# One fill unit behind the last level of a chunked recurrence instead of ahead of the first, and the state stage's exponentials in another order

**Profiler page.** The page is one execution under the profiler, slowest core; times in us unless marked ns, Lnnn a source line. Parts: engine busy times, 40 slices in busy tenths (PEclk is TensorE's granted clock), DMA queues, the critical chain, the costliest instruction groups (busy, mean ns, idle before and its releaser), DMA issues.

```text
span 2255.1 us, 32071 instructions
## 1 busy us (share of the span) xinstructions
PE 2151.8 (95%) x13209; PEld 2023.5 (90%) x13209; DVE 981.2 (44%) x1490; ACT 903.6 (40%) x1269; POOL 1269.5 (56%) x972
## 2 busy tenths in 40 slices
PE   6999999999988999999999999999999799899997
PEld 4999997989888998999979999798988789799997
DVE  5122116446688465121251221534586875622122
ACT  3222323256665544223243232324677446432321
POOL 2666554434489364666646666354445965366662
PEclk8999999999999999999999999999999999899999
DMA  7555664423222283445554446543322235244441
GB/s 279 160 162 174 228 240 149 126 83 87 84 68 83 86 306 114 130 134 174 188 183 126 140 129 231 184 148 87 96 69 82 73 106 177 66 132 129 123 126 61
DMA packets 306921, 311.37 MB, mean 138 GB/s; under 512 B 9923, under 2 KB 285655, under 8 KB 306775
## 3 DMA queue, kind: packets, MB, share of 16 engines
q1 hardware_dynamic: 299671, 303.55, 42.9%
q10 hardware_dynamic: 7104, 5.77, 0.8%
HBM read 305.35 MB, written 3.93 MB: 137 GB/s over the span
## 4 chain that ended last, share of the span: by engine, by line
PE 71%; DVE 13%; ACT 8%; POOL 4%; issue 3%; DMA 1%; SPq 0%; DVEq 0%; ACTq 0%
PE X L580 56%; PE S L580 5%; PE Ab L580 4%; POOL w_lo L521 2%; POOL dec L545 1%; POOL dec L544 1%; ACT w_hi L1013 1%; PE S L697 1%; DVE lev_q L1744 1%; PE X L758 1%; PE S L787 1%; ACT p L1166 1%; DVE mg_lo L1433 1%; DVE y L1547 1%; DVE root L1544 1%
## 5 line engine op out<-in xcount | busy, mean ns | idle before, releaser
L521 POOL TENSOR_TENSOR w_lo<-raw,w_hi 128x512 fp32r<-128x512 f32 (+1 forms) x872 | 1176.5, 1371 | 945.9 <-ACT w_hi L1013 935.9
L1013 ACT ACTIVATE w_hi<-raw 128x1024 fp32r<-128x1024 f32 (+1 forms) x436 | 453.4, 1041 | 721.8 <-PE X L580 687.2
L580 PE MATMUL X<-h_hi,w_hi 128*128 128x384 f32 x1600 | 539.8, 337 | 14.2 <-DVE h_lo L1502 14.2
L580 PE MATMUL X<-h_lo,w_hi 128*128 128x384 f32 x1600 | 536.7, 335 | 0.0
L580 PE MATMUL X<-h_hi,w_lo 128*128 128x384 f32 x1600 | 536.6, 335 | 0.0
L580 PEld LDWEIGHTS X<-h_hi,w_hi 128*128 128x128 f32 x1600 | 301.8, 189 | 26.2 <-DVE h_lo L1502 17.5
L580 PEld LDWEIGHTS X<-h_lo,w_hi 128*128 128x128 f32 x1600 | 301.9, 189 | 0.0
L580 PEld LDWEIGHTS X<-h_hi,w_lo 128*128 128x128 f32 x1600 | 301.8, 189 | 0.0
L1558 DVE TENSOR_TENSOR prod<-X,silu 128x768 f32<-128x768 f32 x44 | 42.1, 957 | 565.7 <-PE X L580 565.7
L580 PE MATMUL X<-act_hi,w_hi 128*128 128x384 f32 x704 | 236.5, 336 | 0.0
L580 PE MATMUL X<-act_hi,w_lo 128*128 128x384 f32 x704 | 235.4, 334 | 0.0
(11 more groups left out here) (357 smaller groups left out, 3160.7 us busy)
## 6 DMA issues: line engine op xcount, KB each, us to landing
raw<-in_w_in SPq DMA_DIRECT2D x124, 512.0 KB, 3.8
raw<-in_ffn_gate SPq DMA_DIRECT2D x88, 512.0 KB, 3.7
raw<-in_ffn_up SPq DMA_DIRECT2D x88, 512.0 KB, 3.7
raw<-in_ffn_down SPq DMA_DIRECT2D x80, 512.0 KB, 3.5
raw<-in_ada_w SPq DMA_DIRECT2D x48, 512.0 KB, 3.9
hold<-in_ada_w SPq DMA_DIRECT2D x29, 512.0 KB, 5.5
first_w<-in_ada_w SPq DMA_DIRECT2D x16, 512.0 KB, 10.5
hold_a<-in_ada_w SPq DMA_DIRECT2D x16, 512.0 KB, 6.5
```

Source lines behind the costliest of these rows:

```text
L521: ins = nc.gpsimd.tensor_tensor(slot(w_lo, u)[:, part], raw_of(u)[:, part], slot(w_hi, u)[:, part], SUB)
L580: mm = nc.tensor.matmul(dst, w[:, k, m * 128:m * 128 + 128], r_, start=start and k + j == 0, stop=stop and k == u.nk - 1 and j == 2)
L1013: A(slot(w_hi, u), raw_of(u), ACT.Copy).then_inc(hi_ready[u.split], 1)
```

**Timings so far.**

- time, median of 3 runs: 2256.92 us (2255.87 to 2257.89)
- profiled execution, its own time: 2256.92 us
- span in the profile: 2255.1 us
- mean granted TensorE clock: 0.989
- TensorE matmuls busy: 2151.8 us (95%)
- GpSimd busy: 1269.5 us (56%)
- VectorE busy: 981.2 us (44%)
- ScalarE busy: 903.6 us (40%)

**Task.**

```python
def gla_chunkwise(q, k, v, logf, s0):
    ...
    def step(S, inp):
        qc, kc, vc, gc = inp
        b = jnp.cumsum(gc, axis=2)
        o_inter = jnp.einsum('bhtk,bhkv->bhtv', qc * jnp.exp(b), S)
        decay = jnp.exp(jnp.where(lower, b[:, :, :, None, :] - b[:, :, None, :, :], -jnp.inf))
        scores = jnp.einsum('bhtk,bhtsk,bhsk->bhts', qc, decay, kc)
        o = o_inter + jnp.einsum('bhts,bhsv->bhtv', scores, vc)
        b_end = b[:, :, -1:, :]
        S = jnp.exp(b_end[:, :, 0, :])[..., None] * S + jnp.einsum('bhsk,bhsv->bhkv', kc * jnp.exp(b_end - b), vc)
        return S, o
    ...

    of, sf = gla_chunkwise(bq, k_f, bi, logf_f, s0f)
    ob, sb = gla_chunkwise(jnp.flip(bq, 1), jnp.flip(k_b, 1), jnp.flip(bi, 1), jnp.flip(logf_b, 1), s0b)
    obr = of + jnp.flip(ob, 1)
    ...
    yb = obr.reshape(b_, t_, WIDTH_B) @ p['w_branch_b'][l]
    g = jax.nn.sigmoid(gts.reshape(b_, t_, N_BRANCH, D_MODEL))
    merged = g[:, :, 0] * ya + g[:, :, 1] * yb + g[:, :, 2] * yc
```

**Change tried.** TensorE, ScalarE and VectorE no longer take a fill unit between the diagonal block and the first item; instead `LEVEL_FILL` deals one behind each of the 14 items, the last too. GpSimd starts its exponents one unit earlier in the list. In the state stage one signal replaces two: VectorE forms the exponents of queries and keys in turn, ScalarE takes the exponentials of both query directions ahead of that of the keys, and VectorE multiplies both query parts and takes its fill unit ahead of the copy of the transposed keys, instead of later on.

```diff
--- before.py
+++ after.py
@@ -448,7 +448,7 @@
 
 
 
-        PRELUDE, LEVEL_FILL = 2, [1] * (len(ITEMS) - 1) + [0]
+        PRELUDE, LEVEL_FILL = 2, [(n + 1) * 14 // len(ITEMS) - n * 14 // len(ITEMS) for n in range(len(ITEMS))]
 
         def raw_of(u):
             if u.raw < 0:
@@ -555,7 +555,7 @@
                     lows(END[L, f"down{f}"] + SPLIT)
                     if f == 0:
                         lows(END[L, "proj"] + SPLIT)
-                        fill(31 + PRELUDE)
+                        fill(30 + PRELUDE)
                         rec_decays()
                         lows(END[L, "out"] + SPLIT)
                         seen.start("fill", 58 * L + 58)
@@ -826,7 +826,6 @@
                                           start=True, stop=True)
                 mm.then_inc(S["lev_prod"], 1)
 
-                fill(1)
                 pe.wait_ge(S["lev_taken"], seen.next("lev_taken"))
                 for n in range(len(ITEMS)):
 
@@ -1270,13 +1268,11 @@
                 act.wait_ge(S["st_exp"], seen.next("st_exp"))
                 bf4 = b_f[:, :].rearrange("p (h t) -> p h t", t=T)
                 bb5 = b_b[:, :].rearrange("p (h b t) -> p h b t", h=HB, b=NB)
-
-                A(k_st[:, :, :], k_st[:, :, :], ACT.Exp).then_inc(S["exp_ready"], 1)
                 A(q_st[:, 0, :, :], bf4[:, :, SEQ:T], ACT.Exp)
+                A(q_st[:, 1, :, :], q_st[:, 1, :, :], ACT.Exp)
                 for d in range(2):
                     A(dend[:, d, :], ends[:, d, 1 + d::NB], ACT.Exp)
-                act.wait_ge(S["st_exp"], seen.next("st_exp"))
-                A(q_st[:, 1, :, :], q_st[:, 1, :, :], ACT.Exp).then_inc(S["exp_ready"], 1)
+                A(k_st[:, :, :], k_st[:, :, :], ACT.Exp).then_inc(S["exp_ready"], 1)
                 fill(2)
 
                 act.wait_ge(S["kn_ready"], seen.next("kn_ready"))
@@ -1757,9 +1753,7 @@
                 for n in range(len(ITEMS) + 1):
                     if n < len(ITEMS):
                         products(n)
-                    if n == 0:
-                        fill(1)
-                    else:
+                    if n >= 1:
                         pick(n - 1)
                         fill(LEVEL_FILL[n - 1])
 
@@ -1771,10 +1765,8 @@
                 qs4 = q_st[:, 1, :, :].rearrange("p h (b t) -> p h b t", b=2)
                 ks4 = k_st[:, :, :].rearrange("p h (b t) -> p h b t", b=2)
                 for h in range(HB):
+                    V.tensor_tensor(qs4[:, h], e4[:, 1, h, 1:3].unsqueeze(2).broadcast_to([128, 2, 128]), bb4[:, h, 1:3, :], SUB)
                     ins = V.tensor_tensor(ks4[:, h], e4[:, 0, h, 0:2].unsqueeze(2).broadcast_to([128, 2, 128]), bf4[:, h, 0:2, :], SUB)
-                ins.then_inc(S["st_exp"], 1)
-                for h in range(HB):
-                    ins = V.tensor_tensor(qs4[:, h], e4[:, 1, h, 1:3].unsqueeze(2).broadcast_to([128, 2, 128]), bb4[:, h, 1:3, :], SUB)
                 ins.then_inc(S["st_exp"], 1)
                 fill(2)
 
@@ -1782,20 +1774,21 @@
                 q3 = proj[:, BQ:BQ + 4, SEQ:T]
                 V.tensor_tensor(k_st[:, :, :], k_st[:, :, :], proj[:, BFF:BFF + 4, 0:256], MUL).then_inc(S["k_dec_ready"], 1)
                 for d in range(2):
+                    ins = V.tensor_tensor(q_st[:, d, :, :], q_st[:, d, :, :], q3, MUL)
+                ins.then_inc(S["q_dec_ready"], 1)
+                fill(1)
+                for d in range(2):
 
                     dve.wait_ge(S["kn_ready"], seen.next("kn_ready"))
                     V.tensor_copy(k_bn[d][0][:, :, :, :].rearrange("p (a h) b c -> p a (h b c)", a=2), X[0][:, :, :]) \
                         .then_inc(S["kn_copied"], 1)
                     if d == 0:
 
-                        dve.wait_ge(S["exp_ready"], seen.next("exp_ready", 2))
+                        dve.wait_ge(S["exp_ready"], seen.next("exp_ready"))
                         pb4 = proj[:, BFB:BFB + 4, :].rearrange("p h (b t) -> p h b t", b=NB)
                         for h in range(HB):
                             ins = V.tensor_tensor(ks4[:, h], ks4[:, h], pb4[:, h, 0:3:2, :], MUL)
                         ins.then_inc(S["k_dec_ready"], 1)
-                        fill(1)
-                    else:
-                        V.tensor_tensor(q_st[:, 1, :, :], q_st[:, 1, :, :], q3, MUL).then_inc(S["q_dec_ready"], 1)
 
                     dve.wait_ge(S["st_ready"], seen.next("st_ready"))
                     if d == 0:
@@ -1804,8 +1797,6 @@
                         V.scalar_tensor_tensor(s_mid[:, d, h, :], s_in[:, d, h, :], dend[:, d, h:h + 1],
                                                X[1][:, 1, h * 128:h * 128 + 128], MUL, ADD)
                     V.tensor_copy(k_bn[d][1][:, :, :].rearrange("p h c -> p (h c)"), X[1][:, 0, :]).then_inc(S["st_taken"], 1)
-                    if d == 0:
-                        V.tensor_tensor(q_st[:, 0, :, :], q_st[:, 0, :, :], q3, MUL)
 
                 dve.wait_ge(S["o_ready"], seen.next("o_ready"))
                 o3 = flat(BQ)
```

**Predicted.** TensorE's idle time in both layers' recurrence was taken to move the end, with GpSimd pacing the loop. Transposes 3.3 us later plus about 1 us for the copy gave 4.2 us per layer, 8.4 over two: 2265.0 us, range 2257 to 2273.

**After the run.** Run time went up by 0.89%.

| | before | changed |
|---|---|---|
| time, median | 2257.36 us (2255.87 to 2257.89) | 2278.09 us (2274.94 to 2278.34) |
| ratio to before, 95% interval | | 1.0089 [1.0077, 1.0101] |
| span in the profile | 2255.1 us | 2276.1 us |
| mean granted TensorE clock | 0.989 | 0.983 |

The change costs 20.7 us. The prediction had 2265.0 us, with 2273 us as its upper end: the direction was right, the size was not.

What follows compares the result with a forecast made beforehand.

Steps and rivals of the forecast that it cites:

- a unit taken out of the front: Ahead of level 0: without the 4.1 us fill unit there, about 4 us of TensorE idle time appears; three units follow the loop.
- the loop would run 1.4 us earlier: Item loop: ScalarE's second-item decays no longer follow two copies, so the last level block comes near 726.8 instead of 728.15.
- the forecast of 3.3 us: Behind the loop, per layer: added unit, gate sigmoid and two query exponentials put key transposes at 742.5 against 739.2.
- the late copy of the transposed keys: State stage: copy behind two query products and an eviction, some 6 us against 5 us cover, about 1 us more per layer.
- The strongest way to the other side: State chain hides behind the added unit, loop saves over 1.4 us; each layer gains 2 us, 2253 us; faster had chance 0.10.

**Why the prediction had the direction and missed the size.**

**The main cause of the measured 20.7 us lies behind the loop, in each layer: the key transposes start 4.7 us later, since one fill unit more stands ahead of them and two query exponentials stand ahead of the key one, and the state products another 3.5 us later, since VectorE multiplies both query parts and takes a unit before it copies the transposed keys.** The loop over the 14 items takes 99.1 us with either kernel. Behind it the two delays make 8.2 us, and 2.2 to 2.4 us follow behind the state products (1.0 us in one layer of another execution). With the unit moved alone the kernel took 11.1 us longer than the one before (2267.1 against 2255.98), with the state stage's order alone 14.2 us (2270.2); so neither half of the change is harmless, and together they cost less than their sum of 25.3 us.

**That a unit taken out of the front leaves TensorE idle there and is done behind the last item instead: right.** TensorE's wait ahead of the first item rose from 1.04 to 4.12 us, and the prediction counted it as newly idle time. The loop is paced by the chain through GpSimd's exponents and VectorE's products, so a unit less of TensorE work in it shortens nothing. The diagonal block and the last item's start lay 99.03 to 99.12 us apart in all eight traces. The forecast of a wait near 4 us was right to 0.2 us.

**That the loop would run 1.4 us earlier: wrong.** The step said that ScalarE, without a gate copy and a weight copy in its way, starts the second item's decays sooner. In the changed kernel it started them 5.91 us behind the start of the diagonal block, and 5.90 us behind it before (timeline of ScalarE, changed kernel):

```profile
634.40 0.34 ACT L1255 ACTIVATE dec<-b_b,neg_mid 128x64 f32<-128x64 f32 x1
636.01 0.35 ACT L1254 ACTIVATE dec<-b_f 128x64 f32<-128x64 f32 x1 [1.27 <-DVE lev_q L1740]
```

It waits 1.27 us for VectorE, since the decays of all items share one buffer per direction, which the first item's products must have read. The trace before already held this: VectorE's product ended at 634.99 us and ScalarE's decays began at 635.02.

```profile
634.44 0.55 DVE L1744 TENSOR_TENSOR lev_q<-dec,proj 128x384 f32<-128x384 f32 x1
...
635.02 0.35 ACT L1255 ACTIVATE dec<-b_f 128x64 f32<-128x64 f32 x1
```

The two copies on ScalarE filled a slot that was idle anyway. Taking those 1.4 us back from the forecast of 3.3 us gives 4.7 us at the transposes, which is what was measured (15.90 against 11.19 us). The rest of that chain was right: gate sigmoid behind the added unit, a table load on either side of it, two query exponentials ahead of the key one, a wait of 1.82 us at the end. With the unit moved and the old order of the exponentials kept, the same stretch took 14.26 us; the order is worth 1.6 us of it.

**That the late copy of the transposed keys would cost about 1 us: the mechanism was right, the size too small by 2.5 us per layer.** The estimate had some 6 us of VectorE work against a cover of 5 us. It took the query products at the 1.22 us that such a product takes alone. VectorE's query product, by line, first in the changed kernel, then in the one before (count, shortest, median and longest in ns):

```profile
L1777 DVE TENSOR_TENSOR q_st<-q_st,proj x4: 2297/2302/2312, 744.9 to 1853.4; 128x1024 f32<-128x1024 f32 x4
```

```profile
L1808 DVE TENSOR_TENSOR q_st<-q_st,proj x2: 1209/1212/1215, 749.4 to 1846.6; 128x1024 f32<-128x1024 f32 x2
```

The second query product of the kernel before, in another line, took 1.21 us too. At its new place the product falls together with GpSimd's weight subtractions, for which ScalarE has just released two slots:

```profile
744.72 10.39 POOL L521 TENSOR_TENSOR w_lo<-raw,w_hi 128x512 fp32r<-128x512 f32 x6 [2.52 <-ACT w_hi L1012]
...
744.87 4.52 DVE L1777 TENSOR_TENSOR q_st<-q_st,proj 128x1024 f32<-128x1024 f32 x2
...
752.43 1.21 DVE L1783 COPY k_bn<-X 128x1024 f32<-128x1024 f32 x1
```

Before, the copy followed the transposes at once (1.10 us behind their start at 739.34 us, where it is now 7.33):

```profile
740.44 1.23 DVE L1787 COPY k_bn<-X 128x1024 f32<-128x1024 f32 x1 [1.25 <-PE X L852]
```

Two products and the eviction of a unit take 7.6 us (744.87 to 752.43), not 4.5 to 5, and TensorE waits 3.36 us. The Trainium skill, page "SBUF — State Buffer", section "Who interferes with whom", says that a VectorE instruction with two SBUF inputs contends with a GpSimd instruction that reads SBUF; the trace agrees, with 2.30 us against 1.21 us for the same product. That the overlap is the reason was read from these rows; no kernel was run in which GpSimd alone was moved away. That VectorE's late copy is what TensorE waits for is shown by a run: with the two products and the eviction put back behind the copy, and nothing else, the stretch fell from 8.6 to 5.07 us in both layers, and the kernel took 2267.16 us.

**What the prediction left out: what the new wait does behind itself, up to 2.4 us per layer.** After 3.36 us without work TensorE ran its state products at a granted clock of 0.50 (1.2 GHz): 3.78 us instead of 1.95. With TensorE kept busy by unused products in that wait, the clock stayed at 1.00, the state products began at the same time, and the rest of the path took 28.06 us instead of 30.40. The Trainium skill, page "TensorE: Matmul & The Clock Gate", section "What's actually happening", says that the throttled clock is the default and that activity releases it; the trace agrees, with 0.50 behind waits of 3.36 and 4.12 us and 1.00 where unused products filled them. The trace before already held the price of such a wait, inside the loop: twelve products that otherwise take 1.5 to 1.6 us took 2.93 us, at a granted clock of 0.50, behind a wait of 2.41 us (timeline, then windows view). A wait does not always bring it: one of 2.27 us at the same item of the changed kernel was followed by 1.00.

```profile
698.34 2.93 PE L840 MATMUL X<-lev_q,lev_k 128*128 128x128 f32 x12 [2.41 <-DVE lev_q L1744]
```

```profile
698.40:701.00 2.60, 2.60 (x13) 2.60 (x13) 2.53 (x5) 0.87 (x2) 2.60 (x4) 0.50 0.28 98
```

Part of this cost is interchangeable with waiting: with the state stage's order alone, one layer had its clock at 1.00 at the state products and lost the same 1.0 us to a wait of 1.37 us for VectorE's next product. In front of the loop the slow clock cost nothing, since the loop has room. In the whole kernel's time, with both waits filled by unused products, the clock's share came out as 1.2 us between overlapping ranges (2275.95 against 2277.11 us), while the two layers' paths were 3.3 us shorter: of the difference, 1.5 us went to a stretch at 0.50 of the clock far behind the path, where the changed kernel had 1.00, and 1.2 us to a later start. Its size in the whole time stays open.

**The strongest way to the other side did not come about:** it needed an earlier loop and a hidden state chain, and neither was there.

In numbers for the first layer: forecast 3.3 and about 1, in all 4.2 us; measured 4.7 + 3.5 + 2.4 = 10.6 us. The missing 6.4 us are 1.4 (no earlier loop), 2.5 (the copy) and 2.4 (slow clock), apart from rounding.

**What to carry to other kernels.**

Where a loop is paced by another engine, filler work for TensorE belongs wherever TensorE would wait anyway; taking a filler out of such a wait moves it behind the loop, where it costs about its length less any wait that it fills there (3.1 of 4.1 us up to the transposes, with the unit moved alone). Before crediting an engine with an earlier start, look at what ended its idle time and at who still reads the buffer that it writes: work that seems to stand in the way may sit in a slot that is idle in any case. And price an instruction at its new place, not at its old one: beside GpSimd's subtractions VectorE's two-input product took 2.30 us instead of 1.21, and a wait of 3.4 us that this opened on TensorE was followed by products at half the clock.

**What the runs showed of the hardware.**

- A wait of 3.36 us on TensorE was followed by 0.50 of the clock for some 5.7 us in one execution (753.7 to 759.4 us) and of 0.52 for 3.4 us in another execution of the same kernel (752.4 to 755.8 us), where the path behind was 1.4 us shorter. Twelve unused products in the wait kept the clock at 1.00.
- A 128x1024 product of two SBUF operands on VectorE took 2.30 us beside GpSimd's subtractions and 1.21 us without them; a 128x256 one came in groups of four that took 3.64 us before, beside the subtractions for most of its time, and 5.23 us beside them throughout, in the kernel with the unit moved alone.
- The granted clock also fell to 0.50 for some 3.4 us at places that no edit touched, in five of eight traces at 810 to 824 us and in another five at 1916 to 1929 us, and the parts of the kernel around these places were 1.5 us and 0.7 to 2.5 us longer then. What decides it is not shown.
